# Two more buffers, another placement of the loads and another order of the jobs in the expert stages

## The edit

`MOE_JOBS` and `MOE_BATCHES` get another order. The two buffers that `hh` and `hl` hold (`spare`) are taken as slots 8 and 9 once the first half of the last batch's first job is computed, that is, behind the last gather. A load no longer goes round: it goes to the buffer that is given back at the earliest step, and the semaphore counts follow from that placement.

```diff
--- before.py
+++ after.py
@@ -73,6 +73,7 @@
 
 ADA = 24 * 2
 MOE_SLOTS = 8
+MOE_LATE = 2
 ORDER = [("rkv", 12), ("lora", 2), ("rwo", 4), ("dilA", 18), ("dilB", 18), ("dilo", 4),
          ("nsa", 10), ("nsao", 4), ("mlp0", 2 * UNITS), ("sb", 12), ("sbo", 4),
          ("mlp1", 2 * UNITS), ("conv", 8), ("convo", 4), ("mlp2", 2 * UNITS), ("moba", 12), ("mobao", 4),
@@ -109,8 +110,8 @@
 
 
 
-MOE_JOBS = ["D0", "Q0", "B0", "F0", "D1", "Q1", "B1", "F1", "D2", "Q2", "B2", "F2", "D3", "B3", "F3", "Q3"]
-MOE_BATCHES = "QBF"
+MOE_JOBS = ['D0', 'B0', 'F0', 'Q0', 'D1', 'B1', 'F1', 'Q1', 'D2', 'B2', 'B3', 'F2', 'Q2', 'D3', 'F3', 'Q3']
+MOE_BATCHES = "BFQ"
 MOE_FIRST = {"D": (0, 1), "F": (4, 1), "B": (8, 2), "Q": (16, 4)}
 
 
@@ -164,7 +165,6 @@
 FRONT_PE = {k: n + 1 for n, k in enumerate(["route", "sel", "counts", "ranked", "gate", "grank", "grow0", "grow1"])}
 FRONT_DVE = {k: n + 1 for n, k in enumerate(["sel", "count", "perm", "pick", "gate", "places0", "grank", "places1", "places2"])}
 FRONT_ACT = {k: n + 1 for n, k in enumerate(["gate", "grow0", "grow1"])}
-MOE_AT = {key: n for n, key in enumerate(MOE_LOADS)}
 
 
 def moe_last(key):
@@ -173,6 +173,21 @@
     if part < 2:
         return MOE_STEP["up", u, part]
     return MOE_STEP["down", u, 0 if job[0] == "D" else 1]
+
+
+
+
+MOE_PLACE = {}
+_late = MOE_STEP["up", max(MOE_BATCH_AT), 0]
+_free = [(0, s) for s in range(MOE_SLOTS)] + [(_late, MOE_SLOTS + s) for s in range(MOE_LATE)]
+MOE_USES = [0] * len(_free)
+MOE_FINAL = {}
+for _key in MOE_LOADS:
+    _step, _s = min(_free)
+    MOE_PLACE[_key] = (_s, MOE_USES[_s], _step)
+    MOE_USES[_s] += 1
+    _free[_free.index((_step, _s))] = (moe_last(_key), _s)
+    MOE_FINAL[_s] = moe_last(_key)
 
 
 ADA_LIST = [(g, k) for g in (0, 1) for k in range(C)] + [(g, k) for k in range(C) for g in (2, 3)] + [(g, k) for g in (4, 5) for k in range(C)]
@@ -196,7 +211,7 @@
 
 def landings(n):
 
-    return 16 * (n // RING + 1 + 3 * EXPERTS // MOE_SLOTS * sum(n >= m for m in MOE_LOADED))
+    return 16 * (n // RING + 1 + MOE_USES[n % RING] * sum(n >= m for m in MOE_LOADED))
 
 
 LANDED_BEFORE = [[landings(max(n for n in range(m) if n % RING == s)) // 16 for s in range(RING)] for m in MOE_LOADED]
@@ -676,7 +691,7 @@
             return named[name]
 
         m_step = sem("m_step")
-        m_landed = landed + [sem(f"m_landed{i}") for i in range(RING, MOE_SLOTS)]
+        m_landed = landed + [sem(f"m_landed{i}") for i in range(RING, MOE_SLOTS + MOE_LATE)]
         done_sem = {"lo": tile_ready["lo"], "down": down_used, "step": m_step}
 
         def tile(g, m):
@@ -753,17 +768,16 @@
         PT = [parts[:, 1024 + S * b:1024 + S * b + S] for b in range(2)]
         Yh, Yl = (a.rearrange("p b n -> p (b n)") for a in (hidh, hidl))
         MSLOT = [ring[:, s_, :] for s_ in range(RING)] + [under[:, BLK * s_:BLK * s_ + BLK] for s_ in range(2 * PREP)]
-        assert len(MSLOT) == MOE_SLOTS
+        MSLOT += [spare[:, BLK * s_:BLK * s_ + BLK] for s_ in range(MOE_LATE)]
 
         def moe_weights(job, part, j, parts_):
-            return MSLOT[MOE_AT[job, part, j] % MOE_SLOTS].rearrange("p (k n) -> p k n", k=parts_)
+            return MSLOT[MOE_PLACE[job, part, j][0]].rearrange("p (k n) -> p k n", k=parts_)
 
         def moe_landed(eng, i, job, part):
             for j in range(len(moe_ranks(job))):
-                n = MOE_AT[job, part, j]
-                s_ = n % MOE_SLOTS
-                before = LANDED_BEFORE[i][s_] if s_ < RING else len(MOE_LOADS) // MOE_SLOTS * i
-                eng.wait_ge(m_landed[s_], 16 * (before + n // MOE_SLOTS + 1))
+                s_, nth, _ = MOE_PLACE[job, part, j]
+                before = LANDED_BEFORE[i][s_] if s_ < RING else MOE_USES[s_] * i
+                eng.wait_ge(m_landed[s_], 16 * (before + nth + 1))
 
         def front(eng, by, i, key):
             table = {"pe": FRONT_PE, "dve": FRONT_DVE, "act": FRONT_ACT}[by]
@@ -909,9 +923,9 @@
 
             def expert_loads(i, before):
                 for n, (job, part, j) in enumerate(MOE_LOADS):
-                    s = n % MOE_SLOTS
-                    if n >= MOE_SLOTS:
-                        sp.wait_ge(m_step, MOE_STEPS * i + moe_last(MOE_LOADS[n - MOE_SLOTS]))
+                    s, _, given = MOE_PLACE[job, part, j]
+                    if given:
+                        sp.wait_ge(m_step, MOE_STEPS * i + given)
                     elif s < RING:
                         let_go(max(m for m in range(before) if m % RING == s))
                     else:
@@ -933,8 +947,7 @@
                     if (what, q) == ("weights", Q0[name]):
                         expert_loads(i, n)
                         for m in range(n, n + RING):
-                            k = max(k for k in range(len(MOE_LOADS)) if k % MOE_SLOTS == m % RING)
-                            held[m] = MOE_STEPS * i + moe_last(MOE_LOADS[k])
+                            held[m] = MOE_STEPS * i + MOE_FINAL[m % RING]
                 if n in held:
                     sp.wait_ge(m_step, held[n])
                 elif n >= RING:
```

## What the kernel has to compute

```python
def hier_moe(h, router_g, router_g_b, router_e, router_e_b, w_gate, w_up, w_down):
    # 4 groups x 8 experts, expert width 256; top-1 group, top-2 experts in it
    ...
    gates = one_hot(g_top)[:, :, None] * inner[:, None, :]
    for gi in range(N_EXPERT_GROUPS):
        hid = silu(einsum('td,edf->tef', xt, w_gate[gi])) * einsum('td,edf->tef', xt, w_up[gi])
        hid = hid * gates[:, gi, :, None]
        out = out + einsum('tef,efd->td', hid, w_down[gi])
```

## Where the time went without the edit

| what | value |
|---|---|
| time, median of 3 runs | 2742.64 us (2740.93 to 2746.4) |
| profiled execution: its own time, its span | 2743.11 us, 2741.3 us |
| TensorE busy, share of the span | 2546.0 us, 93% |
| TensorE in the chain that ended last | 78% |
| loads of the ring in that chain | 4% |
| first expert stage, first down product of D0 to last scatter (the chain) | 502.2 to 805.8 us |
| half an up product of one unit, one down product, a scatter (the chain) | 3.4 to 3.7, 3.4 to 3.6, 1.9 us |
| a gather with its gates (the chain) | 9.2 to 9.8 us |
| second stage: waits of TensorE for expert loads | 22.0 + 13.1 + 2.8 us |

### Profiler output for the unedited kernel

How to read it: one execution, slowest core, us unless ns; L and a number is a source line. 1 busy time by engine, 2 the same in 40 slices (tenths; PEclk the granted TensorE clock), 3 DMA queues, 4 the chain that set the end, 5 groups by cost and what they waited for, 6 DMA issues and landing times.

```text
span 2741.3 us, 51087 instructions
## 1 busy us (share of the span) xinstructions
PE 2546.0 (93%) x21671; PEld 2137.6 (78%) x21671; DVE 1514.4 (55%) x2060; ACT 1100.9 (40%) x1620; POOL 168.7 (6%) x173
## 2 busy tenths in 40 slices
PE   7899989898879999988898999999999899999999
PEld 5877768555449998854556889999999789988998
DVE  5868875211135646421114866666666766667765
ACT  3556643111124434311114554445444354455443
POOL 0034420000000302000000000000000200000000
PEclk9999999999999999999999999999999999999999
DMA  8601123767876454376777325544554625543453
GB/s 344 248 3 65 64 79 118 290 250 309 347 323 233 167 211 158 141 291 281 318 311 316 123 78 184 184 161 148 182 184 154 190 93 184 185 153 121 172 184 123
DMA packets 75177, 525.73 MB, mean 192 GB/s; under 512 B 8802, under 2 KB 12002, under 8 KB 12258
## 3 DMA queue, kind: packets, MB, share of 16 engines
q1 hardware_dynamic: 73824, 513.13, 49.6%
q10 hardware_dynamic: 1154, 9.72, 0.9%
HBM read 518.28 MB, written 1.05 MB: 189 GB/s over the span
## 4 chain that ended last, share of the span: by engine, by line
PE 78%; DVE 12%; DMA 4%; ACT 3%; issue 2%; SPq 1%; POOL 0%; DVEq 0%; ACTq 0%; PEldq 0%
PE ps L1430 13%; PE ps L1385 8%; PE ps L1492 6%; PE ps L974 5%; PE ps L976 5%; PE ps L975 5%; DMA ring<-in_stream 4%; PE ps L1386 4%; PE ps L1496 4%; PE ps L1524 3%; DVE arena L2413 2%; DVE wl L2413 2%; PE ps L1530 2%; DVE arena L2419 2%; PE ps L1542 2%
## 5 line engine op out<-in xcount | busy, mean ns | idle before, releaser
L2413 DVE TENSOR_TENSOR wl<-ring,wh 128x2048 fp32r<-128x2048 f32 x244 | 561.7, 2303 | 336.9 <-ACT wh L1816 321.6
L1816 ACT ACTIVATE wh<-ring 128x2048 fp32r<-128x2048 f32 x244 | 466.3, 1912 | 418.3 <-PE ps L1386 209.8
L1385 PE MATMUL ps<-hx,wh 128*128 128x512 f32 x1024 | 362.5, 396 | 1.3 <-DVE wl L2413 1.3
L1816 ACT ACTIVATE arena<-ps 128x512 f32<-128x512 f32 (+3 forms) x293 | 155.2, 541 | 422.1 <-PE ps L976 153.6
L974 PE MATMUL ps<-hx,wh 128*128 128x256 f32 x1072 | 309.0, 288 | 13.4 <-DVE hx L2413 6.9
L975 PE MATMUL ps<-hx,wl 128*128 128x256 f32 x1072 | 305.1, 285 | 0.0
L976 PE MATMUL ps<-hx,wh 128*128 128x256 f32 x1072 | 305.0, 284 | 0.0
L1430 PE MATMUL ps<-hidh,wh 128*128 128x256 f32 x1024 | 290.4, 284 | 1.0 <-DVE hidl L2413 1.0
L1430 PE MATMUL ps<-hidl,wh 128*128 128x256 f32 x1024 | 289.8, 283 | 0.0
L1430 PE MATMUL ps<-hidh,wl 128*128 128x256 f32 x1024 | 289.7, 283 | 0.0
L1386 PE MATMUL ps<-hx,wl 128*128 128x256 f32 x1024 | 287.1, 280 | 0.0
(11 more groups left out here) (314 smaller groups left out, 4738.5 us busy)
## 6 DMA issues: line engine op xcount, KB each, us to landing
ring<-in_stream SPq DMA_DIRECT2D x388, 1024.0 KB, 4.9
under<-in_stream SPq DMA_DIRECT2D x96, 1024.0 KB, 9.6
arena<-in_wcmp ACTq DMA_DIRECT2D x2, 2048.0 KB, 11.4
arena<-arena SPq DMA_DIRECT2D x48, 71.0 KB, 4.5
arena<-in_lora ACTq DMA_DIRECT2D x1, 2048.0 KB, 11.9
arena<-in_atm ACTq DMA_DIRECT2D x1, 1697.0 KB, 7.1
x<-in_xT SPq DMA_DIRECT2D x1, 1024.0 KB, 5.0
out<-x SPq DMA_DIRECT2D x1, 1024.0 KB, 3.9
```

The lines of the kernel that those rows point to most:

```text
L1385: mm(o.rearrange("p (a s) -> p a s", a=2), w[0], hx[:, :, k, :], start=k == 0, stop=False, skip_group_check=True)
L1816: return nc.scalar.activation(out, in_, ACT.Copy)
L2413: return v.tensor_tensor(out, a, b, op)
```

## Forecast, written ahead of the run

Loads, no longer buffers, were to set the expert stages' pace. Of at most 53 us lost per stage 12 would remain: 41 us gained, twice, 82 us, giving 2660 us, range 2635 to 2697.

## Timing with the edit

The kernel now needs 2.9% less time.

The changed kernel takes 2664.23 us (2658.61 to 2673.82) against 2743.56 us (2740.93 to 2746.4) beside it: ratio 0.9714, 95% interval 0.968 to 0.9748, so about 79 us less. The profiled execution took 2668.7 us, its span is 2666.9 us.

The account below looks back on a forecast made before the run.

Parts of the forecast that it names:

- the time would come out of the load waits and the slow products behind them: Expert stages: idle time plus slow products behind long waits could cost a stage 53 us at most; 41 us gained, twice.
- a block of a Q job, which wants four blocks at a time, waits for a buffer which a D job holds over two units: Long waits in the Q jobs: taking turns, a Q block waits for a held D block, then lands just too late.
- The term for the low clock: Behind each long wait Q products took 1.03 us instead of 0.59, about 2.5 us; six waits make some 15 us.
- The upper bound of 53 us per stage: Expert stage: the most it could lose to idle time and to slow products at the lower clock, 53 us.
- the loads, no longer the buffers, would set the pace: Expert stages: with ten buffers, loads run almost without a gap from the second round on and set the pace.
- 77 blocks had been put at 192: Expert stage: about 77 blocks remain when the late buffers open, put at 192 us of loads.
- The round of D, B, F and Q jobs: Per round, TensorE's 3.5 us pieces and 24 loads at 2.5 us each add up to about 60 us; before, 78.
- The remainder of 12 us per stage: Expert stage: what stays of the loss, some short waits, the last Q job and its scatter, put at 12 us.
- the next stage's first weights would be in time: Next stage's first weights may come a little later, behind the last Q job, but ahead of their use.
- The way to the other side: Last Q blocks hold the ring, next stage lacks weights, waits move to D and B: about 2755 us; slower chance 0.03.

## Review

### Why the prediction was right

The main cause: in the kernel before, TensorE stood still for expert weights that were asked for too late, because the buffers they were to go to were still held; the change lets the loads start earlier (two more buffers, each load to the buffer given back first, another order of the jobs), and these waits fell from 38.3 to 5.9 us in the first expert stage and from 37.9 to 6.7 us in the second. With the low clock behind them, the stages went from 305.0 and 303.2 us to 261.1 and 263.4 us, 83.7 us in sum, and the program from 2743.56 to 2664.23 us; 2660 was forecast. Outside the load waits TensorE idled about 4.9 us per stage before and after, so nothing else was saved.

That the time would come out of the load waits and the slow products behind them was right. All three parts share in it: the new order alone gave ratio 0.9921, the new placement alone 0.9885, both without the two late buffers 0.9824, placement with the late buffers but the old order 0.9797, all three 0.9714. By these ratios, taken away from the whole change, the two buffers are worth about 30 us and the order about 23 us. The order with the late buffers but round-going loads was not tried, so what placement is worth on top of those two stays open.

That a block of a Q job, which wants four blocks at a time, waits for a buffer which a D job holds over two units, was right. When every later expert load of the old kernel brought only half of its bytes, 23.5 us of 38.3 stayed in the first stage and 20.4 of 37.9 in the second: the block behind the D down product was issued at the same step and still landed 3.84 us after its issue, against 4.79 us for the whole block. An earlier issue with all bytes, as in the change, took away more: 5.9 and 6.7 us stayed. The Trainium skill says in "Perfetto Trace Analysis", section Optimization Strategy, that the same gap repeating on the engine that should be full can mean too little room for the next tile; the trace agrees, with waits of 5.40 and 6.26 us in one round and 5.43 and 6.29 us in the next.

The term for the low clock was mis-sized: six long waits at 2.5 us of slow products each were put at 15 us per stage, to be added to the idle time. TensorE's busy time fell by 11.5 us in the first stage and by 8.7 us in the second, with a granted clock of 0.94 before and 0.99 and 0.98 after; with no load wait left (the change with half of the bytes in each later load) it had fallen by 11.8 and 13.9 us. The upper bound of 53 us per stage was near all the same: in that kernel without load waits the stages took 254.9 and 251.5 us, 50 and 52 us below the kernel before.

That the loads, no longer the buffers, would set the pace held, but by a few us only. From 560 to 760 us the transfers stream nearly without a gap (share 0.98, 402 GB/s), and the queue did not run empty from 561.55 us on. The four waits that are left in the first stage ended with loads that had been issued early enough, 7.62 to 16.19 us before they landed, and had stood behind others: loads of this stage that met an empty queue took 4.8 to 5.0 us. From 561.55 us on 77 loads went out, and the last landed at 761.94 us, 200 us where 77 blocks had been put at 192. With half of the bytes in the changed kernel no load wait was left, and the program became 20.6 us shorter, more than the 10 to 16 us put down for a kernel that TensorE paces. TensorE's own work lies right behind: it was busy for 193.92 of the 200 us from 560 on, and half the bytes shortened the stages by no more than 6.2 and 11.9 us. The round of D, B, F and Q jobs was foreseen at 60 us for both, from 78; between the down products of Q0 and Q1 it took 63.2 us (582.97 to 646.16), so this was a little short. The remainder of 12 us per stage was right in size for the second stage and too large for the first, if it is measured by what half the bytes took off.

That the next stage's first weights would be in time held: 362.4 us lay between the two expert stages before, 362.1 after. The way to the other side, waits that move into the stage behind because the last expert blocks hold the ring, does exist, but it is small: with the new placement and buffers under the old order, a ring buffer was let go with the last down product, and 367.1 us lay between the stages. The forecast left out that the stretch ahead of the first expert stage varies: its first product came 7.1 us later in the profiled run, 3.8 us of them before the first expert load went out; why the clock was lower there stays open. What the profiled run lost ahead of the first stage and behind the second (7.1 and 2.7 us) stood in no term of the sum, so that 2660 came as near to 2664.23 us as it did is in part luck.

### What to carry to other kernels

When an engine waits for a load, see first when the buffer was given back and how long the load then took: where the issue itself was late, as here, another buffer, another placement or another order helps, and fewer bytes help less: of 38.3 us of waits in the first stage half the bytes took away 14.8, the earlier issue 32.4. Give each load the buffer that comes free first, rather than the next one round, when buffers are held for unequal times; and put the job that wants many loads at once behind those that want few, so that its loads can run ahead. Then look at whether engine and queue are both nearly full: here half the bytes still gave 20.6 us, and then TensorE's own work was what was left.

### What the runs showed of the hardware

Half a block (512 KB) that met an empty queue landed 3.84 us after its issue, a whole one (1 MB) 4.79 us after: half of the bytes took only a fifth off. Behind one another they count in full: the whole blocks behind this one landed 2.5 us apart, the halves, from the third on, 1.3 us. The Trainium skill, "DMA: Bandwidth & Descriptors", section Anatomy of one DMA, fits a fixed 2.0 us and the bytes at 436 GB/s for the path of another issuing engine; by that, an estimate for these two blocks is 3.2 and 4.4 us, both under what the traces of this queue show.

The fall of the clock can come behind the wait. In the old kernel with half blocks a wait of 4.44 us was followed by one step at full speed and then by four slow ones, which start about 0.85 us apart instead of 0.43:

```profile
614.37 0.61 PE L1493 MATMUL ps<-under,arena 128*32 128x512 f32 x1 [4.44 <-DMA ring<-in_stream]
614.79 1.03 PE L1493 MATMUL ps<-under,arena 128*32 128x512 f32 x1
615.62 1.06 PE L1493 MATMUL ps<-under,arena 128*32 128x512 f32 x1
616.47 1.06 PE L1493 MATMUL ps<-under,arena 128*32 128x512 f32 x1
617.33 1.04 PE L1493 MATMUL ps<-under,arena 128*32 128x512 f32 x1
618.18 0.62 PE L1493 MATMUL ps<-under,arena 128*32 128x512 f32 x1
```

That is the lower of the two levels (1.2 instead of 2.4 GHz). The length of the wait alone does not decide it. In the first stage of the changed kernel the products kept their 0.59 us behind a wait of 1.98 us and took 1.03 us behind one of 2.94 us; but in its second stage they kept 0.59 us behind 3.13 us (at 1328.73 us) and took 1.03 us behind 2.80 us (at 1207.58 us).
